# Gates and branch outputs computed with rows on partitions, the gates' bias turned into a row, the end's weight tiles in groups, and two early steps moved forward

## The diff under test

Gates: 12 units (6 groups of 512 gate columns by 2 windows of 128 rows) take the place of 24. The normed rows are the stationary operand and four weight tiles together are the 512 moving columns, still in three products. The bias now varies along the free axis: TensorE turns its 24 columns into rows, ScalarE takes them from PSUM, and they go through DRAM to come back as one row over all partitions, 512 columns at a time; VectorE adds them and cuts off below in two instructions.

Branch outputs: 4 units for each branch, 128 rows by 512 columns, branch C first, then A, then B; the merged rows are turned by TensorE in four steps of four tiles and taken by ScalarE for the last projection, which keeps its shape. The rounded weights of a gate group lie in one of three regions and the exact ones in another (`ROUND`, `PLAIN`), and the later groups are loaded tile by tile between the units. The first group is loaded in the second phase.

The score levels stand four parts of a gate unit apart (`PER_LEVEL`; a part is 6 matmuls of 512 columns), go on under the outputs of branches C and A, and their differences are made by GpSimd instead of VectorE. The two head weights and one key tile have a semaphore of their own, so the first sums of the end no longer wait for them.

In the first block the squares of the next block's rows come two steps sooner, and `roles`, which makes small marks on VectorE, stands ahead of the block's units instead of after the first forget unit's first half.

```diff
 WHOLE_SLOTS = 16
+GATE_GROUPS = 6
+PLAIN = (2, 3, 5, 2, 3, 5, 2, 1, 3, 0, 4, 5)
+ROUND = (1, 0, 4, 1, 0, 4)
+GROUP_SLOT = (0, 8, 4, 12, 5, 6)
...
+        for g in range(GATE_GROUPS):
+            for o in range(dm.own_win):
+                self.add("gate", (g, o))
+        for kind in ("yc", "ya", "yb"):
+            for o in range(dm.own_win):
+                for j in range(2):
+                    self.add(kind, (o, j))
         for o in range(dm.own_win):
             for j in range(2):
-                self.add("wo", (o, j), use=(ns[j], 4))
+                self.add("wo", (o, j))
         self.end_phase()
-        self.lay_out_whole()
...
         self.places_of = {n: (s, s + SLOTS) for n, s in enumerate(self.slots)}
         self.places_of.update(self.taken)
+    def group_tiles(self, g):
+        dm = self.dm
+        if g < GATE_GROUPS:
+            return [dm.tile["gates"] + 4 * g + i for i in range(4)]
+        if g < GATE_GROUPS + 4:
+            j = (g - GATE_GROUPS) % 2
+            return [dm.tile["out"] + 2 * (4 * j + i) + (g < GATE_GROUPS + 2) for i in range(4)]
+        return [dm.tile["w_o"] + 4 * (g - GATE_GROUPS - 4) + i for i in range(4)]
+    def free_from(self, g, high=False):
+        n = self.first_whole + 16
+        if g == 0:
+            return self.last_use[n + (11 if high else 7)]
+        if g < 3:
+            return self.no["bz", 1] if high else self.last_use[n + 15]
+        return self.no["gate", (g - 3 if g < GATE_GROUPS else 3 + (g - GATE_GROUPS) // 2), 1]
+    def group_landed(self, g):
+        slot = GROUP_SLOT[PLAIN[g]]
+        return 16 * sum(1 for n in range(len(self.loads)) if self.slot(n) == slot) + 64 * sum(1 for f in range(g + 1) if PLAIN[f] == PLAIN[g])
     def sums(self, w):
...
+PER_LEVEL = 4
+    per, begin, span = PER_LEVEL, 1, PER_LEVEL * LEVELS + 4
     for o in range(dm.own_win):
...
-        put(at, "dve", "differences", o, 0)
         put(at, "act", "growth", o, 0)
         for l in range(LEVELS):
+            base = at + 1 + per * l
+            put(base, "dve", "level_operands", o, l)
             if l + 1 < LEVELS:
-                put(at + 1 + 3 * l, "dve", "differences", o, l + 1)
-                put(at + 1 + 3 * l, "act", "growth", o, l + 1)
-            put(at + 1 + 3 * l, "dve", "level_operands", o, l)
-            put(at + 2 + 3 * l, "pe", "scores", o, l)
-            put(at + 3 + 3 * l, "dve", "pick", o, l)
-        g = at + 3 * LEVELS + 1
+                put(base, "pool", "differences", o, l + 1)
+                put(base + 1, "act", "growth", o, l + 1)
+            put(base + 1, "pe", "scores", o, l)
+            put(base + per - 1, "dve", "pick", o, l)
+        g = at + per * LEVELS + 1
         put(g, "pe", "hgrn_outputs", o)
...
-    for i in range(3 * dm.kt):
-        put(max(2 * i, i + 1), "act", "gate_high", i)
-        put(max(2 * i, i + 1) + 1, "dve", "gate_low", i)
-    due, gap = {}, 0
-    for u in range(first, end):
+    put(begin + 2 * span, "sp", "rows_in")
+    for g in range(GATE_GROUPS):
+        for i in range(4):
+            at = (0, 1, 1, 2)[i] if g == 0 else (4, 5, 7, 9)[i] if g == 1 else 8 * g - 5 + (0, 1, 3, 5)[i]
+            put(at, "act", "gate_high", g, i)
+            put(at + (g > 0), "dve", "gate_low", g, i)
+    for g in range(3, GATE_GROUPS + 6):
...
         for i in range(3):
             for o in range(dm.own_win):
                 sp.dma_start(B["own_h"][:, i, o, :], D["own_h"][i, o]).then_inc(E["e_in"], 16)
-        sp.dma_start(B["kp"][:], D["own_h"][3, 0]).then_inc(E["e_in"], 16)
+        sp.dma_start(B["kp"][:], D["own_h"][3, 0]).then_inc(E["head_in"], 16)
         for i, name in enumerate(("hgrn_norm_w", "gdn_norm_w")):
-            sp.dma_start(B["head_w"][:, i, :], bass.AP(io[name].tensor, 0, [[0, P], [1, P]])).then_inc(E["e_in"], 16)
...
+    loaded = 16 * 3 * dm.own_win
     def gate(u, part):
-        _, (i,), (n, _) = U.list[u]
-        s, own = U.place(n) - SLOTS, BLK - dm.own
-        wh, wl, hh = B["w_split"][:, 0, s], B["w_split"][:, 1, s], B["h_high"]
+        g, o = U.list[u][1]
+        wh, wl, hh = region(B, ROUND[g], True), region(B, PLAIN[g], True), B["h_high"]
+        high, low = slice(BLK - dm.own + o * P, BLK - dm.own + (o + 1) * P), slice(o * P, (o + 1) * P)
         if part == 0:
             p.wait_taken(pe, u - BANKS)
-            pe.wait_ge(*E.from_start("g_low_made", i + 1))
-            if i == 0:
+            pe.wait_ge(*E.from_start("g_low_made", 4 * (g + 1)))
+            if g == 0:
                 pe.wait_ge(S["own_low"], 1)
-        for k in range(part * KT // 2, (part + 1) * KT // 2):
-            for j, (w, h) in enumerate(((wh, hh[:, k, own:BLK]), (wh, hh[:, k, 0:dm.own]), (wl, hh[:, k, own:BLK]))):
-                x = mm(p.result(u)[:, 0:dm.own], w[:, k, :], h, start=(k == 0 and j == 0), stop=(k == KT - 1 and j == 2))
-        if part == 1:
+        for k in range(part * KT // 4, (part + 1) * KT // 4):
+            for i, (rows, w) in enumerate(((high, wh), (high, wl), (low, wh))):
+                x = mm(p.result(u)[:], hh[:, k, rows], w[:, :, k, :], start=(k == 0 and i == 0), stop=(k == KT - 1 and i == 2))
+        if part == 3:
             x.then_inc(S["unit"], 1)
+    def turn_bias():
+        p.wait_own_over(pe)
+        turn(N[1][0:3 * KT, 0, :], B["cols"][:, dm.b_gate:dm.b_gate + 3 * KT], ident).then_inc(E["bias_turned"], 1)
     def sums_from_start(o):
         if o == 0:
-            p.wait_own_over(pe)
+            pe.wait_ge(*E.from_start("bias_taken", 1))
             pe.wait_ge(*E.from_start("e_in", loaded))
         else:
...
+    def branch_c(u, part):
+        o, j = U.list[u][1]
+        g = GATE_GROUPS + j
+        if part == 0:
+            begin(u, g)
+            pe.wait_ge(*E.from_start("yc_turned", 2 * (o + 1)))
+        for k in range(part * KT // 4, (part + 1) * KT // 4):
+            x = mm(p.result(u)[:], B["y"][:, KT + k, o * P:(o + 1) * P], region(B, PLAIN[g])[:, :, k, :], start=(k == 0), stop=(k == KT - 1))
+        if part == 3:
+            x.then_inc(S["unit"], 1)
...
+    def turn_m(n):
+        o, j = divmod(n, 2)
+        pe.wait_ge(*E.from_start("merged", 4 + n + 1))
+        if n == 0:
             pe.wait_ge(*E.from_start("yb_turned", dm.own_win))
-        summed(p.result(u)[:, dm.own:2 * dm.own], U.place(n), 4, 4).then_inc(S["unit"], 1)
-        summed(p.result(u)[:, 0:dm.own], U.place(n), KT, KT).then_inc(S["unit"], 1)
+        if n >= 2:
+            pe.wait_ge(*E.from_start("m_made", n - 1))
+        for i in range(4):
+            x = turn(G[n % 2][:, i, :], sum_rows(B, o, j)[:, i * P:(i + 1) * P], ident)
+        x.then_inc(E["m_turned"], 1)
...
+    def gate_high(g, i):
+        act.wait_ge(S["unit"], U.free_from(g, True) + 1)
+        act.wait_ge(S["w_in"][GROUP_SLOT[PLAIN[g]]], U.group_landed(g))
+        fn(region(B, ROUND[g], True)[:, i], region(B, PLAIN[g])[:, i], ACT.Copy).then_inc(E["g_high_made"], 1)
+    def take_bias():
+        p.wait_own_over(act)
+        act.wait_ge(*E.from_start("bias_turned", 1))
+        fn(B["gate"][0:3 * KT, 2, 0:P], N[1][0:3 * KT, 0, :], ACT.Copy).then_inc(E["bias_taken"], 1)
+    def take_m(n):
+        act.wait_ge(*E.from_start("m_turned", n + 1))
+        fn(turned(B, n // 2, 4 * (n % 2), 4), G[n % 2][:], ACT.Copy).then_inc(E["m_made"], 1)
...
+    def cut_off(n, u, g, o=None):
+            ts(x, p.result(u)[:], LEAST, None, ALU.max).then_inc(E["low_cut"], 1)
         else:
-            if i >= 4:
-                dve.wait_ge(E["gate_out"][i % 4], 16 * (i // 4))
-            ts(B["gate"][:, i % 4, :], p.result(u)[:, 0:dm.own], B["cols"][:, dm.b_gate + i:dm.b_gate + i + 1], LEAST, ALU.add, ALU.max).then_inc(S["free"][u % BANKS], 1)
+            c = n - dm.own_win
+            if c < 2:
+                dve.wait_ge(*E.from_start("silued", c + 1))
+            else:
+                dve.wait_ge(E["gate_out"][c % 2], 16 * (c // 2))
+            dve.wait_ge(*E.from_start("bias_in", 16 * (g + 1)))
...
-    def merge_ab(u, d):
+    def weighed(u, m, out):
         dve.wait_ge(S["unit"], u + 1)
-        dve.wait_ge(E["gate_in"][d % 2], 48 * (d // 2 + 1))
-        if d > 0:
-            dve.wait_ge(*E.from_start("merged", 3 * d))
-        tmp = lambda i: B["tmp"][:, i, :]
-        tt(tmp(0), p.result(u)[:, 0:dm.own], gate_tile(B, dm, d, 0), ALU.mult).then_inc(E["merged"], 1)
-        tt(tmp(1), p.result(u)[:, dm.own:2 * dm.own], gate_tile(B, dm, d, 1), ALU.mult).then_inc(S["free"][u % BANKS], 1)
+        dve.wait_ge(E["gate_in"][m % 3], 16 * (m // 3 + 1))
+        tt(out, p.result(u)[:], B["gate"][:, (m + 2) % 3, :], ALU.mult).then_inc(S["free"][u % BANKS], 1)
         p.wait_taken(dve, u)
-        dve.wait_ge(*E.from_start("merged", 3 * d + 1))
-        tt(tmp(0), tmp(0), tmp(1), ALU.add).then_inc(E["merged"], 1)
-    def merge_c(u, d):
-        dve.wait_ge(S["unit"], u + 1)
-        dve.wait_ge(*E.from_start("merged", 3 * d + 2))
-        tmp = lambda i: B["tmp"][:, i, :]
```

(27 more changed lines are left out.)

## What the kernel has to compute

```python
h = rmsnorm(x, norm_w)                                   # x: 2048 x 1024, float32
proj = einsum('bsd,dc->bsc', h, w_in)                    # split in the parts of branches A, B, C and g_all (3072 columns)
gates = sigmoid(g_all + b_gate).reshape(b, s, 3, 1024)
y_a = (a_b * causal_dwconv(a_c * a_x, conv_a) * silu(a_z)) @ w_out_a            # 512 -> 1024
y_b = (head_rmsnorm(hgrn2_chunked(...), hgrn_norm_w) * silu(b_z)) @ w_out_b     # 512 -> 1024
y_c = (head_rmsnorm(gated_delta_chunked(...), gdn_norm_w) * silu(c_z)) @ w_out_c  # 1024 -> 1024
merged = gates[..., 0, :] * y_a + gates[..., 1, :] * y_b + gates[..., 2, :] * y_c
return rmsnorm(x + merged @ w_o, final_norm_w)
```

## Where the time went without the edit

| what | before |
|---|---|
| time, median of 3 runs | 1164.84 us (1163.7 to 1170.58) |
| time of the profiled execution | 1168.47 us |
| span of its slowest core | 1166.7 us (cores 1153.0 to 1166.7) |
| busy in the span: PE, DVE, ACT, POOL | 94%, 66%, 52%, 9% |
| chain that ended last: PE, DVE, DMA, ACT | 68%, 17%, 6%, 5% |
| mean granted clock of the slowest core | 0.964 |

### Its profile

The page is one execution under the profiler, slowest core; times in us unless marked ns, Lnnn a source line. Parts: engine busy times, 40 slices in busy tenths (PEclk is TensorE's granted clock), DMA queues, the critical chain, the costliest instruction groups (busy, mean ns, idle before and its releaser), DMA issues.

```text
span 1166.7 us, 21452 instructions; the slowest of 8 cores (1153.0 to 1166.7 us)
## 1 busy us (share of the span) xinstructions
PE 1091.2 (94%) x7870; PEld 877.2 (75%) x7870; DVE 768.1 (66%) x2149; ACT 604.5 (52%) x1451; POOL 102.9 (9%) x106
## 2 busy tenths in 40 slices
PE   3969889999999999999999999989999988889997
PEld 2758677788788788777887878875788677888873
DVE  6777976877877868878777785564565167663221
ACT  4666953756864666684465663442422255563001
POOL 0112200101110110110010110000000210000000
PEclk9979989999999999999999999999999979998899
DMA  8955759645846545752753586764631444458500
GB/s 242 302 180 168 248 166 277 199 139 182 258 122 202 181 138 168 248 172 59 252 156 106 165 281 185 215 201 120 212 83 56 136 146 150 135 175 271 209 28 36
DMA packets 180216, 203.25 MB, mean 174 GB/s; under 512 B 57872, under 2 KB 140560, under 8 KB 180112
## 3 DMA queue, kind: packets, MB, share of 16 engines
q1 hardware_dynamic: 180112, 201.88, 55.6%
HBM read 155.45 MB, written 46.40 MB: 173 GB/s over the span
## 4 chain that ended last, share of the span: by engine, by line
PE 68%; DVE 17%; DMA 6%; ACT 5%; issue 4%; SPq 1%; POOL 0%; DVEq 0%; ACTq 0%; POOLq 0%
PE proj L858 12%; PE proj L855 12%; PE proj L816 6%; PE proj L2226 5%; PE proj L2137 3%; PE G L1058 3%; DVE states_cv L1524 3%; PE proj L2249 3%; PE proj L819 2%; PE N L1086 2%; DMA kept_w_exact<-w_tiles 2%; PE N L996 2%; DMA blocks_scratch<-windows_ak 1%; PE G L1046 1%; PE G L1024 1%
## 5 line engine op out<-in xcount | busy, mean ns | idle before, releaser
L855 PE MATMUL proj<-kept_h_high,kept_w_split 128*128 128x512 f32 x688 | 232.7, 403 | 1.9 <-ACT states_kp L1254 1.7
L858 PE MATMUL proj<-kept_w_split,kept_h_high 128*128 128x512 f32 x512 | 175.7, 409 | 5.2 <-DVE kept_SH L1639 3.0
L855 PEld LDWEIGHTS proj<-kept_h_high,kept_w_split 128*128 128x128 f32 x688 | 130.3, 189 | 32.9 <-issue 3.7
L855 PE MATMUL proj<-kept_h_low,kept_w_split 128*128 128x512 f32 x344 | 135.1, 393 | 0.0
L1524 DVE SCALAR_TENSOR_TENSOR states_cv<-states_craw,kept_cols,states_cv 128x256 f32<-128x256 f32 x288 | 121.1, 486 | 17.9 <-ACT states_cv L1210 17.9
L1874 POOL TENSOR_TENSOR states_cv<-states_cv,states_craw 128x512 f32<-128x512 f32 x48 | 66.5, 1385 | 623.8 <-ACT states_craw L1218 623.8
L858 PEld LDWEIGHTS proj<-kept_w_split,kept_h_high 128*128 128x128 f32 x512 | 98.2, 192 | 27.8 <-DVE kept_SH L1639 3.4
L858 PE MATMUL proj<-kept_w_split,kept_h_low 128*128 128x512 f32 x256 | 101.4, 396 | 0.0
L816 PE MATMUL proj<-kept_xr,kept_w_whole 128*128 128x260 f32 (+1 forms) x384 | 91.4, 388 | 0.0
L2137 PE MATMUL proj<-kept_h_high,kept_w_split 128*128 128x256 f32 x576 | 80.3, 299 | 0.0
L816 PEld LDWEIGHTS proj<-kept_xr,kept_w_whole 128*128 128x128 f32 x384 | 71.1, 191 | 10.0
(11 more groups left out here) (302 smaller groups left out, 1986.3 us busy)
## 6 DMA issues: line engine op xcount, KB each, us to landing
kept_w_split<-split_scratch SPq DMA_DIRECT2D x42, 1024.0 KB, 8.9
kept_w_exact<-w_tiles SPq DMA_DIRECT2D x62, 512.0 KB, 4.4
kept_w_whole<-w_tiles SPq DMA_DIRECT2D x60, 512.0 KB, 5.7
split_scratch<-kept_w_split SPq DMA_DIRECT2D x14, 1024.0 KB, 8.6
kv_scratch<-states_cv SPq DMA_DIRECT2D x48, 256.0 KB, 5.4
kept_xr<-x_turned SPq DMA_DIRECT2D x16, 512.0 KB, 7.2
blocks_scratch<-windows_ak SPq DMA_DIRECT2D x16, 512.0 KB, 5.4
windows_vin<-kv_scratch SPq DMA_DIRECT2D x16, 512.0 KB, 6.0
```

The lines of the kernel that those rows point to most:

```text
L855: x = mm(p.result(u)[:, 0:cols.stop - cols.start], w[:, s, k, :], h[:, k, cols], start=start, stop=stop)
L858: x = mm(p.result(u)[:], h[:, k, at:at + P], w[:, s:s + 4, k, :], start=start, stop=stop)
```

## A guess before measuring

TensorE was taken to bound the kernel. End phase 15 + 3.6 + 2 - 3, some 18 us, plus 9 in the first block, gave about 27 us less: 1138 us, with 8 in 10 between 1121 and 1154.

## Timing with the edit

Run time went down by 1.1%.

| | before | changed |
|---|---|---|
| time, median | 1166.21 us (1163.7 to 1170.58, 4 runs) | 1153.22 us (1152.44 to 1156.49, 4 runs) |
| ratio, 95% interval | | 0.989 (0.9853 to 0.9927) |
| same comparison on a second chip | 1154.46 us | 1145.41 us, ratio 0.9917 (0.9872 to 0.9961) |
| span of the profiled run, slowest core (all cores) | 1166.7 us (1153.0 to 1166.7) | 1154.6 us (1136.7 to 1154.6) |

A forecast was written before the change was run, and what follows sets the result against it.

The forecast's parts named there:

- a gate stretch whose clock falls: Gate stretch: a denser stretch at a clock of 0.86 instead of 0.91 would give 6 us of the gain back.
- 15 of the 17.6 us of idle time among the gates go: Gate stretch: of TensorE's 17.6 us idle, 15.4 is score levels waiting for VectorE's operands; 15 us should go.
- GpSimd takes the differences and VectorE gets free: Gate stretch: moving differences to GpSimd, with wider level spacing, should help remove 15 us of idle time; not priced alone.
- The wider gate matmuls save 3.6 us: Gate matmuls: 576 of 256 columns cost 69.4 us, 288 of 512 columns 65.8, so 3.6 us less.
- Turning the merged rows: End phase: turning the merged rows adds about 3 us.
- The outputs stay near 65 us: Branch outputs: same columns in all, already streaming without a gap, so their 65 us at a clock of 0.86 should stay.
- A shorter wait for the first sums returns 2 us: End phase: a shorter wait ahead of the first sums returns about 2 us.
- The first block gives 9 us: First block: squares' 5.3 us wait vanishes, marks' 4.4 us shrinks to about 1; about 8 us, 9 with the clock.
- The way to a slower time: End phase: 2 MB weight groups land late, nine holding TensorE 4 us each, and marks delay the first units: 1177 us.

## Afterwards

### Why the prediction had the direction right and the size wrong

The direction was right and the size was off by half: a gain of 27 us, to 1138, was forecast, and 13 us measured, 1166.2 to 1153.2. The main cause of the measured gain is that the gate stretch became 15.4 us shorter (119.8 to 104.4 us, medians of the cores on the second of the two chips that ran both kernels), of which only 5.4 us is idle time that went. Of the other 10 us, some 8 are work that now stands elsewhere (TensorE is busy for 2.7 us more ahead of the stretch, 4.3 more in the branch outputs and 0.9 more in the last projection), so that from the end of the second phase to the end the kernel gained 6.2 us (229.4 to 223.2 us, the sums of the four last stages): 4.0 us of idle time and about 2 of busy time. On the first chip this part gained 9.5 us (239.6 to 230.1), with a granted clock in the outputs that was higher in the changed kernel. The first phase gave 3.0 us more on the first chip and 1.3 on the second. That 1153.2 us still lies 1 us inside the stated range (1121 to 1154, with 8 in 10) is luck: the lower gain in that range was meant for a gate stretch whose clock falls, and the clock there did not fall (0.94 and 0.94 on the first chip, 0.96 and 0.95 on the second).

- **15 of the 17.6 us of idle time among the gates go.** This is the step that failed. Idle time there fell from 17.5 to 12.1 us, and ahead of the first gate it rose from 2.9 to 5.4, so from the second phase's end on only 4 us went (28.3 to 24.3, all four stages), and 1.4 of these stand again at the end of the second phase, as a wait for VectorE's last mark. I took the waits of the score levels as the levels' own, to be removed by more room. They were the place where TensorE met lists that it had run ahead of. With each level's matmuls placed 1.4 us later, the levels' waiting fell from 14.5 to 1.2 us on one core, and the gate units' own rose from 0.7 to 12.8. What feeds both is one loop: the landing of a weight tile, VectorE's cut-off of a finished gate unit, ScalarE's three steps of its sigmoid, ScalarE's rounding of the next weight tile, VectorE's low part of that tile and the level's operands, each in its engine's fixed order. In the gate stretch (940 to 1046 us, core 0 of the changed kernel on the second chip) the two engines wait for each other, ScalarE for VectorE's cut-offs and VectorE for ScalarE's roundings; waits of ScalarE for a tile that had not landed come to 5.9 us, in two waits:

```profile
ACT end_gate L2394 <- DVE end_gate L2522: 25.2, 9, 5.1
ACT kept_w_split L2403 <- DMA kept_w_whole<-w_tiles: 5.9, 2, 3.2
...
DVE end_t_split L2505 <- ACT kept_x_split L2403: 8.4, 5, 2.3
DVE kept_w_split L2505 <- ACT kept_w_split L2403: 7.8, 6, 2.3
```

In the kernel before, on the same chip and core, VectorE waited 3.1 us for roundings among its gates. The chain of the changed kernel on the same core (start us, us, what) shows one turn of the loop:

```profile
961.26 0.64 ACT end_gate L2394
...
961.93 0.64 ACT end_gate L2396
...
963.13 1.05 ACT kept_x_split L2403
...
964.21 0.07 DVE end_t_split L2505
964.27 1.08 issue
965.35 0.35 DVE end_kq L2549
965.70 0.40 DVE end_kq L2550
```

The operands (end_kq) come only after a gate's sigmoid and a weight tile have passed through both engines, and TensorE had waited 2.5 us for this level when they came. Which part of the loop sets its pace was not tried; it is not the amount of VectorE's work alone, as putting 11.8 us of differences back on VectorE left the idle time at 11.8 us. The Trainium skill, "PSUM — Partial Sum Buffer", section "Engine vs sequencer instructions", says that the queues of ScalarE, VectorE and GpSimd are strictly first in, first out. This trace agrees: a pair of operand steps of 0.75 us, which needs nothing of that gate or tile, runs behind all of it.

- **GpSimd takes the differences and VectorE gets free.** This brought little. With the differences back on VectorE the gate stretch took 105.4 us instead of 104.4 and idled for 11.8 instead of 12.1. GpSimd's 14 pairs of subtractions cost 28.0 us instead of 11.8, and VectorE's 24 weight splits beside them 33.1 us instead of 29.3. So VectorE lost 3.8 us of the 11.8 it was freed of, 2.1 of them in one split beside GpSimd's weighing of the heads. The Trainium skill, "SBUF — State Buffer", section "Who interferes with whom", says that a VectorE instruction with two inputs in SBUF contends with a GpSimd instruction that reads SBUF. This trace agrees: the four splits that began with more than 0.5 us of a GpSimd instruction still to run took about 1630 ns, those that ran alone 1212 to 1226.

- **The wider gate matmuls save 3.6 us.** Right in kind and somewhat too large. Issued as halves of 256 columns again, the gates kept TensorE busy for 94.8 us instead of 92.5 and took 2.1 us longer. Turning the merged rows, priced at 3 us, took 2.4 (16 turns on one core).

- **The outputs stay near 65 us.** Their own matmuls did not change: 55.7 us before and 28.3 + 27.8 = 56.1 us after, at full clock on one core. The step forgot that the levels that I let run on under them must be paid there. The stage grew from 56.7 to 59.8 us; of its 1.1 us of idle time none was left, and the rest is paid in full.

- **A shorter wait for the first sums returns 2 us.** It turned around: 18.4 us from the second phase's end to the first gate became 23.7. The DMA wait for the head weights (1.2 to 3.0 us by core, second chip) gave way to one of 0.2 to 1.1 for the core's own rows, but the first level's matmuls, which waited 0.8 us, wait 4.2 to 7.8 us. With that level placed behind the first gate part, the gate waited 5.7 us in its stead. Besides, the bias's turn waits 1.4 us for VectorE's last mark, just before this stretch begins.

- **The first block gives 9 us.** Too large. The squares' wait (5.3 us) and the marks' wait (5.0 us, medians of the cores) both vanished, but a wait for ScalarE's forget key right behind the place of the marks grew from 0.9 to 5.9 us, one for a weight split just ahead of the place of the squares' wait from 1.2 to 4.3, and one for a state of the recurrence behind it from 0.3 to 1.5. With both moves undone the first phase was 5 us longer on a third chip, compared with other edits of the changed kernel there, and the whole time about 3; between the two whole kernels the first phase differed by 3.0 us on the first chip and 1.3 on the second.

- **The way to a slower time** (weight groups landing late and holding every gate unit) did not occur as priced: among the gate units TensorE waited 0.7 us for a weight split in the changed kernel. Late tiles showed only as ScalarE's 5.9 us above.

The gain was 13 us on the chip where the branch outputs ran at a clock of 0.86 before and 0.915 after, and 9 us where both had 1.00. The intervals of the two ratios overlap (0.9853 to 0.9927 and 0.9872 to 0.9961), so that the clock made the difference is not shown. Why the changed kernel got the higher clock on the first chip was not tried. Which share of the 5.4 us of idle time comes from fewer and wider cut-offs and which from spacing the levels wider wasn't tried either.

### What to carry to other kernels

A wait in the profile names the instruction that reached the late list first, and giving that one more room moves the wait to the next. Before pricing a removed wait in full, ask what TensorE meets next on the same two engines' lists: here 9.3 of 10.6 us came back in the first block, and 12.1 of 13.3 when the levels were placed later. Ask, too, what the moved steps now stand ahead of: a weight split ahead of the old wait came late. And work that is moved out of a stretch with idle time into one without is paid in full there, so a stretch that became 15 us shorter may be worth 6.

### What the runs showed of the hardware

The granted clock of the same code was not the same on two chips. The branch outputs of the kernel before, in which TensorE idled for at most 1.1 us, ran at 0.86 on both dies of the first chip and at 1.00 (2.4 GHz) on the second, 63.8 against 56.7 us, in one profiled run each. In slices of 10 us of the first chip's run the clock stood at 0.81 for the start of that stage:

```profile
1080.00:1090.00 10.00, 10.00 (x39) 8.48 (x39) 3.21 (x8) 0.00 (x0) 0.00 (x0) 0.81 0.68 230
```

The Trainium skill, "TensorE: Matmul & The Clock Gate", section "Seeing it yourself" in Part 1, describes a peak-current limiter that holds a die at 13/16 of the full clock once three of its cores run dense matmuls. The row of 0.81 agrees with that level. In the profiled run of the second chip, with the same load on all its cores, the stage stood at 1.00 on all eight, so that on this evidence it cannot be counted on either way. In the changed kernel on the first chip one die's outputs ran at 0.86 to 0.89 and the other's at 0.94 to 0.96.

The two GpSimd subtractions of 128x256 of a level took 905 and 1090 ns on average where VectorE took 419 ns for each, 2.4 times as long together (1995 / 838), with VectorE at work beside them. One of them took between 610 and 1705 ns. Two rows of the changed kernel, core 0 on the second chip, show a split that began while GpSimd was subtracting, and took 1.63 us where one alone takes 1.21 to 1.23:

```profile
1007.18 1.06 POOL L2667 TENSOR_TENSOR end_dx<-end_g 128x256 f32<-128x256 f32 x1
...
1007.70 1.63 DVE L2505 TENSOR_TENSOR kept_w_split<-kept_w_whole,kept_w_split 128x1024 fp32r<-128x1024 f32 x1
```

Where the split began first, it kept its 1.2 us and the subtraction was the long one: the subtraction that began at 926.3 us, while a split of 1.22 us was running, took 1.62 us.
